# Feed-forward kernel: the second group's product in banks of its own, half of it ahead of the first activation's turning, and gate rows in banks 5 and 6

### What does this kernel compute?

```python
SEQ, D_MODEL, D_FF = 256, 1024, 2816

def swiglu_2(h, w13, w2):
    a, b = jnp.split(h @ w13, 2, axis=-1)
    return (jax.nn.silu(a) * b) @ w2

def ffn_sublayer(h, m, g, w13, w2, base):
    hn = modulate(rms_norm(h, g), m[:, :, base], m[:, :, base + 1])
    return h + 0.5 * m[:, :, base + 2] * swiglu_2(hn, w13, w2)

def adaln(cond, w, b):                       # the modulation rows m
    m = jax.nn.silu(cond) @ w + b
    return m.reshape(m.shape[:-1] + (N_MOD, D_MODEL))
...
    for l in range(DEPTH):                   # first block: 4 feed-forwards, no gate
        x = x + 0.5 * swiglu(rmsnorm(x, g_ffn1[l]), w_ffn1_gu[l], w_ffn1_down[l])
        x = x + hybrid_mixer(rmsnorm(x, g_mix[l]), ...)
        x = x + 0.5 * swiglu(rmsnorm(x, g_ffn2[l]), w_ffn2_gu[l], w_ffn2_down[l])
    ...
    for i in range(DEPTH):                   # second block: 5 feed-forwards with a gate
        x = ffn_sublayer(x, m_l, norm_g[i, 0], ffn_w13[i, 0], ffn_w2[i, 0], 0)
        if ctx_here:                         # layer 0 alone
            ctx = ffn_sublayer(ctx, m_c, norm_g[i, 0], ffn_w13[i, 0], ffn_w2[i, 0], 0)
        ...
        x = ffn_sublayer(x, m_l, norm_g[i, 2], ffn_w13[i, 1], ffn_w2[i, 1], 6)
```

### Which lines change?

The second group's gate and up product goes to banks 2 and 3. Its first unit (u0+2) is multiplied ahead of the first activation's turning, which goes to bank 4; then come both halves of the gate rows in banks 5 and 6, the second unit (u0+3), a wait until ScalarE has copied the gate rows, and the first down product. From the third group on all is as before. ScalarE splits unit u0+3 ahead of the first SiLU and unit u0+4 ahead of the first turned activation, and copies both halves of the gate right behind that activation; VectorE splits u0+3 ahead of the first multiplication. The waits for the modulation rows and for the gate's copies move accordingly.

```diff
--- before.py
+++ after.py
@@ -940,6 +940,8 @@
                     bank = ph.get("banks", (0, 2))[g % 2]
                     if g == 1:
                         settle(summed, "mods_added")
+                        if ph.get("gate"):
+                            take("gate_read", 2)
 
                     def part(u, ks, blocks):
                         wait_lo(pe, u)
@@ -1005,18 +1007,18 @@
                 u0, f = ph["u0"], ph["f"]
                 n0 = f * GROUPS
 
-                def gu(u, k0, lead, blocks=range(NB)):
+                def gu(u, k0, lead, blocks=range(NB), bank=0):
 
                     wait_lo(pe, u, lead)
                     for c in range(4):
                         for b in blocks:
-                            i = three(ps[:, b, :], HThi[:, k0 + c, b * P:(b + 1) * P], HTlo[:, k0 + c, b * P:(b + 1) * P],
+                            i = three(ps[:, bank + b, :], HThi[:, k0 + c, b * P:(b + 1) * P], HTlo[:, k0 + c, b * P:(b + 1) * P],
                                       whi[:, u % RING, c * 512:(c + 1) * 512], wlo[:, u % RING, c * 512:(c + 1) * 512],
                                       k0 + c == 0, k0 + c == DC - 1)
                     if NB - 1 in blocks:
                         i.then_inc(s_used, 1)
 
-                def turn_act(lead, ahead=False):
+                def turn_act(lead, ahead=False, bank=2):
 
                     pe.wait_ge(sem("ffn_act"), lead + (n0 + 1))
                     if not ahead:
@@ -1026,7 +1028,7 @@
                             pe.wait_ge(sem("ffn_act_lo"), lead)
                     for c in range(2):
                         for b in range(NB):
-                            i = nc.tensor.transpose(ps[:, 2, c * SEQ + b * P:c * SEQ + (b + 1) * P], av[:, b, c * P:(c + 1) * P], ident)
+                            i = nc.tensor.transpose(ps[:, bank, c * SEQ + b * P:c * SEQ + (b + 1) * P], av[:, b, c * P:(c + 1) * P], ident)
                     i.then_inc(sem("ffn_turned"), 1)
 
                 def down(u, b, c, own, first=False, last=False):
@@ -1042,17 +1044,21 @@
                     wait_lo(pe, u, lead)
                     pe.wait_ge(sem("ffn_act_lo"), g + 1)
 
-                def step(lead, first):
-
-                    pe.wait_ge(sem("ffn_act"), lead + (n0 + 1))
-                    gu(u0 + 2, 0, lead)
-                    gu(u0 + 3, 4, lead)
+                def down_step(lead, first):
+
                     down_ready(u0 + 4, lead, lead + n0)
                     for c in range(2):
                         for b in range(NB):
                             i = down(u0 + 4, b, c, 0, first and c == 0)
                     i.then_inc(s_used, 1)
                     turn_act(lead + 1)
+
+                def step(lead):
+
+                    pe.wait_ge(sem("ffn_act"), lead + (n0 + 1))
+                    gu(u0 + 2, 0, lead)
+                    gu(u0 + 3, 4, lead)
+                    down_step(lead, False)
 
                 for b in range(NB):
                     take("h_ready")
@@ -1061,16 +1067,18 @@
                         norm_turn(nb, 1)
                     take("h_ready")
                     gu(u0 + 1, 4, 0, [b])
-                turn_act(0)
+                settle(summed, "mods_added")
+                gu(u0 + 2, 0, 0, bank=2)
+                turn_act(0, bank=4)
                 if ph["gate"]:
-                    settle(summed, "mods_added")
-                    gate_rows(ph, 0, 3)
-                step(0, True)
+                    for half in range(2):
+                        gate_rows(ph, half, 5 + half)
+                gu(u0 + 3, 4, 0, bank=2)
                 if ph["gate"]:
-                    take("gate_read")
-                    gate_rows(ph, 1, 3)
+                    take("gate_read", 2)
+                down_step(0, True)
                 with pe.Fori(1, GROUPS - 2) as i:
-                    step(i, False)
+                    step(i)
 
                 L, d9, d10 = GROUPS - 2, u0 + 3 * GROUPS - 2, u0 + 3 * GROUPS - 1
                 pe.wait_ge(sem("ffn_act"), L + n0 + 1)
@@ -1089,8 +1097,6 @@
                     norm_turn(nx, 0)
                 down(d10, 1, 0, 1)
                 down(d10, 1, 1, 1, last=True).then_inc(s_used, 1)
-                if ph["gate"]:
-                    take("gate_read")
                 if ph["mods"]:
                     pe.wait_ge(s_made, made_by[f])
 
@@ -1371,19 +1377,19 @@
                     split.upto(first_unit[n] + RING)
                     u0, n0 = ph["u0"], ph["f"] * GROUPS
 
-                    def silu(lead):
+                    def silu(lead, bank=0):
                         act.wait_ge(s_used, lead * RING + (u0 + 2) if isinstance(lead, int) and lead == 0
                                     else lead * RING + (u0 + 1))
                         for b in range(NB):
                             scale = 1.0 if ph["rstd"] is None else ph["rstd"][:, b:b + 1]
-                            A(sg[:, b, :], ps[:, b, 0:GW], ACT.Silu, scale=scale).then_inc(sem("ffn_silu"), 1)
-
-                    def act_hi(lead, own=0):
+                            A(sg[:, b, :], ps[:, bank + b, 0:GW], ACT.Silu, scale=scale).then_inc(sem("ffn_silu"), 1)
+
+                    def act_hi(lead, own=0, bank=2):
                         act.wait_ge(sem("ffn_turned"), lead + (n0 + 1))
-                        A(AT[own][0][:], ps[:, 2, :].rearrange("p (c t) -> p c t", c=2), ACT.Copy).then_inc(sem("ffn_act_hi"), 1)
-
-                    def step(lead, first):
-                        silu(0 if first else lead)
+                        A(AT[own][0][:], ps[:, bank, :].rearrange("p (c t) -> p c t", c=2), ACT.Copy).then_inc(sem("ffn_act_hi"), 1)
+
+                    def step(lead, bank=0):
+                        silu(lead, bank)
                         split_hi(act, u0 + 3, lead)
                         act_hi(lead)
                         split_hi(act, u0 + 4, lead)
@@ -1395,14 +1401,18 @@
                         for st, name in enumerate(("c", "c_ctx")):
                             r = VEC_ROWS[name]
                             A(cond[:, :, st], vec[:, r:r + DC], ACT.Silu).then_inc(sem("conditions"), 1)
-                    step(0, True)
+                    split_hi(act, u0 + 3)
+                    silu(0)
+                    split_hi(act, u0 + 4)
+                    act_hi(0, bank=4)
                     if ph["gate"]:
-                        gate_copy(ph, 0, 3, 0.5)
-                    with act.Fori(1, GROUPS - 1) as i:
-                        step(i, False)
+                        for half in range(2):
+                            gate_copy(ph, half, 5 + half, 0.5)
+                    split_hi(act, u0 + 5)
+                    step(1, bank=2)
+                    with act.Fori(2, GROUPS - 1) as i:
+                        step(i)
                     split.at = u0 + 3 * GROUPS
-                    if ph["gate"]:
-                        gate_copy(ph, 1, 3, 0.5)
                     silu(GROUPS - 1)
                     act_hi(GROUPS - 1, 1)
                     split.upto(split.at + 1)
@@ -1754,23 +1764,30 @@
                 elif kind == "ffn":
                     split.upto(first_unit[n] + RING)
                     u0, n0 = ph["u0"], ph["f"] * GROUPS
-                    def times_up(lead):
+                    def times_up(lead, bank=0):
                         for b in range(NB):
                             dve.wait_ge(sem("ffn_silu"), lead * 2 + (2 * n0 + b + 1))
                             if ph["rstd"] is None:
-                                i = V.tensor_tensor(av[:, b, :], sg[:, b, :], ps[:, b, GW:2 * GW], ALU.mult)
+                                i = V.tensor_tensor(av[:, b, :], sg[:, b, :], ps[:, bank + b, GW:2 * GW], ALU.mult)
                             else:
-                                i = V.scalar_tensor_tensor(out=av[:, b, :], in0=ps[:, b, GW:2 * GW], scalar=ph["rstd"][:, b:b + 1],
+                                i = V.scalar_tensor_tensor(out=av[:, b, :], in0=ps[:, bank + b, GW:2 * GW], scalar=ph["rstd"][:, b:b + 1],
                                                            in1=sg[:, b, :], op0=ALU.mult, op1=ALU.mult)
                         i.then_inc(sem("ffn_act"), 1)
 
-                    def act_lo(lead, own=0):
+                    def act_lo(lead, own=0, bank=2):
                         dve.wait_ge(sem("ffn_act_hi"), lead + (n0 + 1))
-                        V.tensor_tensor(AT[own][1][:], ps[:, 2, :].rearrange("p (c t) -> p c t", c=2), AT[own][0][:].bitcast(F32),
+                        V.tensor_tensor(AT[own][1][:], ps[:, bank, :].rearrange("p (c t) -> p c t", c=2), AT[own][0][:].bitcast(F32),
                                         ALU.subtract).then_inc(sem("ffn_act_lo"), 1)
 
-                    def step(lead):
-                        times_up(lead)
+                    def first_step():
+                        split_lo(dve, u0 + 3)
+                        times_up(0)
+                        split_lo(dve, u0 + 4)
```

(10 more changed lines are left out.)

### Where does the old version spend its time?

The page is one execution under the profiler, slowest core; times in us unless marked ns, Lnnn a source line. Parts: engine busy times, 40 slices in busy tenths (PEclk is TensorE's granted clock), DMA queues, the critical chain, the costliest instruction groups (busy, mean ns, idle before and its releaser), DMA issues.

```text
span 2648.5 us, 31149 instructions
## 1 busy us (share of the span) xinstructions
PE 2478.9 (94%) x11415; PEld 2019.8 (76%) x11415; DVE 1706.2 (64%) x1912; ACT 1149.1 (43%) x1338; POOL 1336.8 (50%) x691
## 2 busy tenths in 40 slices
PE   7998898999999899999989989989999999997998
PEld 6886677788788676778868868867778878876886
DVE  6776557777776645667777667654667567555544
ACT  4444453444443535344443444344254444454433
POOL 4994120699897212079779859920078079000000
PEclk9999999999999999999989989989999999998999
DMA  7664333666565433477757758744167567552553
GB/s 246 224 226 150 112 104 119 215 229 222 195 226 194 139 127 98 140 242 253 256 198 262 242 179 255 252 137 153 35 223 242 183 226 239 186 175 96 188 186 110
DMA packets 312483, 495.29 MB, mean 187 GB/s; under 512 B 14478, under 2 KB 221610, under 8 KB 312266
## 3 DMA queue, kind: packets, MB, share of 16 engines
q1 hardware_dynamic: 289306, 412.54, 47.2%
q0 software_dynamic: 22800, 80.54, 9.2%
q10 hardware_dynamic: 288, 1.05, 0.1%
HBM read 493.02 MB, written 1.05 MB: 187 GB/s over the span
## 4 chain that ended last, share of the span: by engine, by line
PE 78%; DVE 9%; POOL 6%; ACT 4%; issue 2%; ACTq 0%; DMA 0%; DVEq 0%; SPq 0%; PEldq 0%; PEld 0%; POOLq 0%
PE ps L780 75%; DVE wlo L453 2%; POOL arena L712 2%; POOL arena L702 2%; PE ps L1029 2%; ACT whi L440 1%; POOL arena L714 1%; PE ps L909 1%; DVE HTlo L1714 1%; POOL arena L687 1%; POOL arena L733 1%; PE ps L902 0%; DVE arena L1708 0%; ACTq L372 0%; ACT work L1318 0%
## 5 line engine op out<-in xcount | busy, mean ns | idle before, releaser
L453 DVE TENSOR_TENSOR wlo<-raw,whi 128x2048 fp32r<-128x2048 f32 (+5 forms) x405 | 1087.3, 2687 | 482.1 <-ACT whi L440 477.9
L780 PE MATMUL ps<-whi,HThi 128*128 128x512 f32 (+3 forms) x2328 | 937.9, 403 | 49.0 <-DVE HTlo L1714 17.0
L440 ACT ACTIVATE whi<-raw 128x2048 fp32r<-128x2048 f32 (+4 forms) x405 | 752.7, 1861 | 414.1 <-PE ps L780 407.7
L780 PE MATMUL ps<-wlo,HThi 128*128 128x512 f32 (+3 forms) x2328 | 916.5, 394 | 0.0
L780 PE MATMUL ps<-whi,HTlo 128*128 128x512 f32 (+3 forms) x2328 | 915.4, 393 | 0.0
L780 PEld LDWEIGHTS ps<-whi,HThi 128*128 128x128 f32 (+1 forms) x2328 | 444.8, 191 | 151.3 <-DVE HTlo L1714 20.4
L780 PEld LDWEIGHTS ps<-wlo,HThi 128*128 128x128 f32 (+1 forms) x2328 | 443.8, 191 | 94.3
L780 PEld LDWEIGHTS ps<-whi,HTlo 128*128 128x128 f32 (+1 forms) x2328 | 444.7, 191 | 84.7
L712 POOL TENSOR_TENSOR arena<-arena 128x1024 f32<-128x1024 f32 (+1 forms) x170 | 490.9, 2888 | 9.7
L702 POOL TENSOR_TENSOR arena<-arena,cond 128x1024 f32<-128x1024 f32 x184 | 441.3, 2404 | 32.2 <-DMA arena<-in_mod_w_dram 24.7
L687 POOL DMA_DIRECT2D arena<-in_mod_w_dram x144 | 114.0, 792 | 464.1 <-DVEq L372 393.6
(11 more groups left out here) (212 smaller groups left out, 1588.7 us busy)
## 6 DMA issues: line engine op xcount, KB each, us to landing
raw<-in_ffn_w_dram SPq DMA_DIRECT2D x330, 512.0 KB, 4.5
raw<-in_w_ffn_gu_dram SPq DMA_DIRECT2D x176, 512.0 KB, 4.6
arena<-in_mod_w_dram POOLq DMA_DIRECT2D x144, 512.0 KB, 4.0
raw<-in_w_ffn_down_dram SPq DMA_DIRECT2D x88, 512.0 KB, 4.3
raw<-in_w_in_dram SPq DMA_DIRECT2D x40, 1024.0 KB, 5.0
raw<-in_even_w_in_dram SPq DMA_DIRECT2D x12, 1024.0 KB, 5.1
raw<-in_conv_w_in_dram SPq DMA_DIRECT2D x12, 1024.0 KB, 5.1
raw<-in_w_out_dram SPq DMA_DIRECT2D x8, 1024.0 KB, 5.0
```

Of the source, the lines that this page charges most:

```text
L440: i = nc.scalar.activation(whi[0:rows, r, a:b], raw[0:rows, r, a:b], ACT.Copy)
L453: i = nc.vector.tensor_tensor(wlo[0:rows, r, a:b], raw[0:rows, r, a:b], whi[0:rows, r, a:b].bitcast(F32), ALU.subtract)
L780: return nc.tensor.matmul(o, lhsT, rhs, start=first, stop=last)
```

### How fast was the old version?

| | before |
|---|---|
| median of 3 runs | 2652.4 us (2649.71 to 2655.95) |
| the profiled execution's span | 2648.5 us |
| TensorE (PE) busy | 2478.9 us, 94% |
| VectorE (DVE) busy | 1706.2 us, 64% |
| ScalarE (ACT) busy | 1149.1 us, 43% |
| GpSimd (POOL) busy | 1336.8 us, 50% |
| chain that ended last | PE 78%, DVE 9%, POOL 6%, ACT 4%, issue 2% |
| mean granted TensorE clock | 0.974 |

### What did the forecast say?

The PE array paces the feed-forwards, except in each first group. 13.8 us of idle time, less 1.0 in the sixth and half a microsecond in the second, plus 2 of clock: about 14 us, so 2638.5 us, range 2631 to 2647.

### Faster or slower?

New time over old: 0.9952, so close to no change.

The changed kernel takes 2641.5 us (median of 6 runs, 2634.3 to 2644.3) beside 2651.1 us (6 runs, 2648.2 to 2656.0) of the kernel before. The ratio is 0.9952, with a 95% interval of 0.9942 to 0.9962: by the ratio some 12.7 us faster, by the two medians 9.6. The profiled execution spans 2634.8 us where that of before spans 2648.5, 13.7 less. First the page of the changed kernel: span, engines, and shares of the chain that ended last.

The account below looks back on a forecast made before the run.

Parts of the forecast that it names:

- The mechanism: First group of each feed-forward: TensorE idles ahead of the turning, 19.0 us in nine; 24 matmuls (5.4 us) fill it.
- The idle time: First waits of the nine feed-forwards: 13.8 us of 19.0 go, depending on unit u0+2's low half.
- the reading of when VectorE is ready: Low half of u0+2: ready at 1145.43 in the fourth, no wait left; at 1356.73 in the fifth, 2.1 us stays.
- The clock: Behind the longer waits the granted clock falls to 0.65 over 4 us, about 1.4 us lost; 2 us added.
- four such stretches: Four feed-forwards with a lowered clock: it should recover where the wait goes wholly (the fourth), elsewhere perhaps.
- The second feed-forward's end: Second feed-forward: GpSimd ends about when TensorE does, and may take half a microsecond back.
- The sixth feed-forward, given back: Sixth feed-forward: its 1.0 us gain is lost, TensorE waiting 4.57 us behind GpSimd's last sums, whose start doesn't move.
- The other side: Every feed-forward: reordered splits cost some 2 us waiting for u0+3 or the down product, about 2658 us; chance slower 0.02.

### Why was the prediction right in its total and wrong in three of its terms?

**The mechanism, right.** The prediction said that only the first group of each feed-forward leaves TensorE idle ahead of the turning, 19 us in the nine, and that 24 matmuls put there (5.4 us) cover it. In the changed kernel no first turning is waited for (18.8 us of such waits before, none after). With the turning alone put back ahead of those matmuls, and everything else as changed, the kernel took 2674.6 us, 0.8% more than the kernel before (ratio 1.0083), against a ratio of 0.9952 with the change whole. So the main cause of the measured gain is the half group of matmuls ahead of the first turning. The reordered splits, the banks and the gate rows together bring nothing without it: the splits even delay the activation (a wait of 4.88 us, not 2.81, in the second feed-forward), which the matmuls hide. The forecast wrote the splits down only as a danger; they are one, behind cover.

**The idle time, too large.** The beginnings of the nine feed-forwards, from the first wide product to the third turning, were to lose 13.8 us of idle time; they lost 9.1 (22.5 to 13.4). The largest shares of what is missing are 2.7 us in the eighth, 1.6 in the ninth and 1.1 in the fifth; the second lost 0.9 more than forecast. The step that failed is the reading of when VectorE is ready, for the third unit's low half above all: it took each time from the trace of before, as if VectorE's instructions kept their length. For the third unit it held about in two that keep a wait: the fifth kept 2.26 us where 2.1 was forecast, the second 0.81 where it was 1.7. But the fifth's wait at a normalization grew from 0.56 to 1.44 us, which the forecast left out. In the eighth it failed. There VectorE's two HTlo (instructions that write the low part of the turned input) took 4.05 us and the low halves of two units behind them 8.50, because GpSimd's products and sums ran at the same time, and TensorE waited 2.08 us where 0 was forecast. With GpSimd's work in the eighth begun some 11 us later, HTlo took 1.45 us, a low half 2.29, the wait went, and the beginning took 49.06 us, not 53.36. In the ninth, without GpSimd, the first turning's wait of 1.26 us went, but one of 1.80 us showed at the turning of the second token block's input, where it was 0.28. In the kernel before, most of the matmuls ahead of it took 0.63 us, at a granted clock of 0.68 (window 2445 to 2449 us), and so ended only when VectorE was nearly ready; in the changed kernel they took 0.39.

**The clock, too small.** Two us were added for the clock; the same matmuls in the nine beginnings took 6.9 us less, over the whole span 6.1 less. The forecast had seen what a wait does: behind a first wait of 2.82 us in the fourth feed-forward the granted clock was 0.65 over 4 us. It found four such stretches and then counted one and a half of them, since it was sure that the clock recovers only where the wait goes wholly. That step failed: behind the first turning all four recovered, though three of these feed-forwards kept a shorter wait ahead of their third unit. The windows, the kernel before first (second, fourth, fifth and sixth feed-forward), then the changed one (second, fifth, sixth; in the fourth it is 1.00 too, from 1148 to 1152 us):

```profile
494.00:498.00 4.00, 4.00 (x13) 3.12 (x12) 3.62 (x1) 2.63 (x3) 3.65 (x3) 0.57 0.75 244
1149.00:1153.00 4.00, 4.00 (x12) 3.09 (x12) 3.45 (x3) 2.81 (x3) 3.86 (x2) 0.57 0.41 142
1357.00:1361.00 4.00, 3.33 (x14) 3.23 (x15) 3.61 (x4) 2.27 (x3) 3.84 (x3) 0.57 0.72 230
1565.00:1569.00 4.00, 3.52 (x15) 3.33 (x16) 3.48 (x3) 3.32 (x3) 3.67 (x4) 0.60 0.74 195
```

```profile
494.00:498.00 4.00, 4.00 (x22) 3.30 (x21) 2.23 (x3) 2.40 (x2) 3.68 (x2) 1.00 1.03 331
1355.00:1359.00 4.00, 4.00 (x29) 3.66 (x28) 2.77 (x2) 2.94 (x4) 2.90 (x3) 1.00 0.91 293
1561.00:1565.00 4.00, 4.00 (x28) 3.63 (x27) 0.91 (x2) 3.22 (x4) 3.68 (x3) 1.00 1.09 374
```

The four before lose 4 us times 0.43, 0.43, 0.43 and 0.40, or 6.8 us, about the 6.9 measured. The fourth feed-forward gained 4.38 us, 2.82 of idle time and 1.56 of clock. The second gained 1.45 us beside its idle time, the fifth 2.4, the sixth 1.7. The fifth lost no idle time at all (3.6 us before, 3.7 after: 2.26 us for the third unit in place of 3.08 for the turning, and the longer wait at the normalization) and yet was 2.4 us shorter, so the feed-forwards in which the forecast gave the clock only a chance were worth more than the one that it was sure of. The Trainium skill, page "TensorE: Matmul & The Clock Gate", section "What's actually happening", says that the array's default state is the throttled one and that activity releases it. By that rule, the trace agrees: 0.65 behind a wait, 1.00 without it. But not every such wait costs clock. The fifth's wait of 2.26 us for its third unit was followed by 1.00 (window 1349 to 1353 us), and in the kernel with GpSimd's last entry left out of the second feed-forward the same wait, 2.28 us, by 0.57 (1348 to 1352). So of the clock a part is luck.

**The second feed-forward's end, the largest miss.** Half a microsecond was to go back to GpSimd there, whose sums would hold TensorE at the end; 3.5 us did, the stretch from the second feed-forward's last turning to the third's first product growing from 14.67 to 18.17 us. The profile puts TensorE's wait of 4.7 us down to GpSimd's last sum, and the forecast had named that hold. It is not the cause. With TensorE's hold on GpSimd taken away the stretch was still 17.33 us, with a wait of 3.9 us for VectorE; the hold by itself was worth 0.84. With the products and sums of GpSimd's last modulation entry left out of the second feed-forward, the stretch was 13.06 us in the changed kernel and 13.08 in the kernel before. So what lost 3.5 us is VectorE held off by GpSimd: coming some 6 us earlier, VectorE's two HTlo met other GpSimd instructions and took 4.46 us, where they took 2.02. The changed kernel, then the kernel before, each in the timelines of VectorE and GpSimd:

```profile
663.70 4.46 DVE L1724 TENSOR_TENSOR HTlo<-arena,HThi 128x512 fp32r<-128x512 f32 x2
...
661.09 3.75 POOL L702 TENSOR_TENSOR arena<-arena,cond 128x1024 f32<-128x1024 f32 x2
664.93 4.35 POOL L712 TENSOR_TENSOR arena<-arena 128x1024 f32<-128x1024 f32 x2
```

```profile
670.06 2.02 DVE L1714 TENSOR_TENSOR HTlo<-arena,HThi 128x512 fp32r<-128x512 f32 x2
...
664.72 5.67 POOL L712 TENSOR_TENSOR arena<-arena 128x1024 f32<-128x1024 f32 x2
```

In the changed kernel the pair starts while the product of GpSimd runs (to 664.84) and then meets the sums (664.93 to 669.28). In the kernel before it starts at 670.06, 0.3 us before the sums end. TensorE waits 3.3 us longer there (4.72 us, not 1.43), and behind that wait the eight turnings of the next input take 1.97 us, at a granted clock of 0.54 (window 668 to 672 us), not 1.09. The Trainium skill, page "SBUF — State Buffer", section "Who interferes with whom", says that a VectorE instruction with two inputs in SBUF contends with a GpSimd instruction that reads SBUF, since its second input comes through an interface that the two share. HTlo and the low halves have two such inputs. The traces agree: 4.46 us beside GpSimd, 1.29 with its entry left out.

**The sixth feed-forward, given back: wrong by little.** The 1.0 us of idle time gained there was to be lost again because GpSimd's chain ends the stage. GpSimd does end it: TensorE waits 4.72 us ahead of the last turning but one, as it had waited 4.57. But GpSimd's chain itself took 172.7 us from its first load to its last sum, not 174.2, and the work behind it 0.9 us less, and so the feed-forward as far as its last turning gained 2.5 us (192.8 to 190.3), the same to 0.7 us in all five profiled runs of the changed order of work. With the turning put back, where the first wait was 4.45 us, it took 190.2 us too: this gain isn't the filled wait's.

**The other side.** The danger named was a wait of 2 us in every feed-forward for the fourth unit or the down product, some 2658 us in all. The changed kernel's timelines show none in any of the nine beginnings.

**Sum.** Forecast: 13.8 idle, less 1.5 to GpSimd, and 2 of clock: about 14. Measured in the traces: 9.1 idle, 6.9 of clock, 3.5 lost behind the second feed-forward, 0.1 lost elsewhere in the feed-forwards: 12.4, and 12.7 by the ratio of the timed runs. The total came out because an idle gain read 4.7 us too large and a clock gain read 4.9 us too small cancel: that is luck. What is left, 2.1 us more lost than forecast, is well inside the range.

### What carries over to other kernels?

When independent matmuls can stand between a product and the turning of its result, count two gains: the wait itself, and the slow clock behind it, which here was worth three quarters as much again (6.9 us beside 9.1), though not every wait was followed by it. When VectorE's work then comes earlier while GpSimd is busy, don't read its durations from the old trace: ask which of its instructions have two inputs in SBUF and what GpSimd will be doing then, and take both the time alone and the time beside it as bounds. And before a wait is believed of the engine that the profile names, take that wait away: here it had hidden another one, 3.9 us long, behind it.

### What did the runs show of the hardware?

That VectorE is held off by GpSimd was not expected at this size: a pair of HTlo took 1.29 to 1.45 us alone and 4.05 to 4.46 beside GpSimd, and two low halves 8.50 us against 4.6 (twice 2.29). Even an instruction of 8 elements in a partition took 2.29 us (the line below, VectorE in the changed kernel's fifth feed-forward), where the median of its line is 0.17; that GpSimd held this one too is inferred and wasn't tried.

```profile
1344.65 2.29 DVE L1692 SCALAR_TENSOR_TENSOR modc<-modc,vec 128x8 f32<-128x8 f32 x1
```

How the two fall together is partly chance: the eighth feed-forward's beginning took 53.36, 53.26 and 49.04 us in three kernels that are the same there, and 51.30, 52.53 and 50.58 in the kernel before and two variants of it that are the same there.
